# An mLSTM cell: the causal mask as a product in PSUM, the exponential straight from PSUM, the division folded into the norm

## The diff under test

The mask, which VectorE applied with a maximum, is now added in PSUM by a bf16 product of the identity with a 0/BIG matrix, one for each three heads. ScalarE takes the exponential per head straight from PSUM, with the column as its bias; the turned keys, which reuse those banks, wait for the exponential. VectorE takes mean and variance of the undivided sums, and adds LN_EPS times the squared denominator to the variance, so that the division falls away. The norm is six operations of ScalarE, with scale and bias per row, and VectorE's gating comes after the weighing of the next chunk's scores. The sums have two buffers. GpSimd makes two more constants.

```diff
@@ -1541,6 +1541,9 @@
                 cell = lambda i, n: flat[:, i * 784:i * 784 + ML_HEADS * n].rearrange("p (h d) -> p h d", h=ML_HEADS)
                 ex, S, kw, qC, state = cell(0, P), cell(1, P), cell(2, P), cell(3, HD), cell(4, HD)
                 hh = qmT[:, :, :].rearrange("p j s -> p (j s)")[:, 0:ML_HEADS * P].rearrange("p (h d) -> p h d", h=ML_HEADS)
+                qC = [qC, sb("qC_odd", [P, ML_HEADS, HD], at=ph)]
+                ident_bf, future_bf = sb("ident_bf", [P, P], BF16, at=ph), sb("future_bf", [P, P], BF16, at=ph)
+                floor6, shift6 = sb("floor6", [P, ML_HEADS], at=ph), sb("shift6", [P, ML_HEADS], at=ph)
                 den = sb("den", [P, ML_HEADS], at=ph)
                 stat6, mv6 = sb("stat6", [P, ML_HEADS, 6], at=ph), sb("mv6", [P, ML_HEADS, 2], at=ph)
                 std6 = sb("std6", [P, ML_HEADS], at=ph)
@@ -1633,6 +1636,12 @@
                         then(nc.gpsimd.affine_select(out=row_sel[:, :, :], in_=row_sel[:, :, :], compare_op=ALU.not_equal,
                                                      fill=1.0, base=0, pattern=[[-1, ML_HEADS], [0, P]], channel_multiplier=1))
                         then(nc.gpsimd.memset(v_aug[:, :, :, ML_DH:HD], 1.0))
+                        then(nc.gpsimd.memset(ident_bf[:, :], 0.0))
+                        then(nc.gpsimd.affine_select(out=ident_bf[:, :], in_=ident_bf[:, :], compare_op=ALU.not_equal,
+                                                     fill=1.0, base=0, pattern=[[-1, P]], channel_multiplier=1))
+                        then(nc.gpsimd.memset(future_bf[:, :], 0.0))
+                        then(nc.gpsimd.affine_select(out=future_bf[:, :], in_=future_bf[:, :], compare_op=ALU.is_ge,
+                                                     fill=BIG, base=0, pattern=[[1, P]], channel_multiplier=-1))
                         nc.gpsimd.memset(decay_out[:, :], 0.0).then_inc(consts, 1)
 
                     @block.sync
@@ -1832,7 +1841,8 @@
 
                 cell_phase(ph, locals_of=dict(qT=qT, kT=kT, v_aug=v_aug, ogate=ogate, row_sel=row_sel, cols=cols, top_row=top_row,
                                               ex=ex, S=S, kw=kw, qC=qC, state=state, den=den, stat6=stat6, mv6=mv6, std6=std6,
-                                              decay=decay, hh=hh))
+                                              decay=decay, hh=hh, ident_bf=ident_bf, future_bf=future_bf, floor6=floor6,
+                                              shift6=shift6))
 
         def cell_phase(ph, locals_of):
 
@@ -1840,9 +1850,11 @@
             qT, kT, v_aug, ogate, row_sel, cols, top_row = (d[n] for n in ("qT", "kT", "v_aug", "ogate", "row_sel", "cols", "top_row"))
             ex, S, kw, qC, state, den = (d[n] for n in ("ex", "S", "kw", "qC", "state", "den"))
             stat6, mv6, std6, decay, hh = (d[n] for n in ("stat6", "mv6", "std6", "decay", "hh"))
+            ident_bf, future_bf, floor6, shift6 = (d[n] for n in ("ident_bf", "future_bf", "floor6", "shift6"))
             HD = ML_DH + 1
             s = lambda n: sem("p5_" + n, ph)
-            spread, compared, exped, weighed = s("spread"), s("compared"), s("exped"), s("weighed")
+            spread, exped, weighed = s("spread"), s("exped"), s("weighed")
+            shifted, h_normed = s("shifted"), s("h_normed")
             k_turned, k_weighed, inter, intra, added = s("k_turned"), s("k_weighed"), s("inter"), s("intra"), s("added")
             updated, state_ready, var6, std_done = s("updated"), s("state_ready"), s("var6"), s("std_done")
             h_ready, h_turned, h_out, inter_read = s("h_ready"), s("h_turned"), s("h_out"), s("inter_read")
@@ -1863,9 +1875,12 @@
                         z = slice(c * P, (c + 1) * P)
                         if c:
                             pe.wait_ge(k_weighed, c)
-                        for h in range(ML_HEADS):
-                            last = nc.tensor.matmul(pair(0, P)[h // 3][:, h % 3, :], row_sel[:, h, :], top_row[:, z],
-                                                    start=True, stop=True)
+                        for i in range(2):
+                            nc.tensor.matmul(pair(0, P)[i], ident_bf[:, :], future_bf[:, :].unsqueeze(1).broadcast_to([P, 3, P]),
+                                             start=True, stop=False)
+                            for j in range(3):
+                                last = nc.tensor.matmul(pair(0, P)[i][:, j, :], row_sel[:, 3 * i + j, :], top_row[:, z],
+                                                        start=False, stop=(j == 2))
                         last.then_inc(spread, 1)
                         if c:
                             pe.wait_ge(state_ready, c)
@@ -1873,7 +1888,7 @@
                             last = nc.tensor.matmul(pair(2, P)[h // 3][:, h % 3, :], kT[:, h, z], qT[:, h, z], start=True, stop=True)
                         last.then_inc(scored, 1)
                         if c < N_CHUNKS - 1:
-                            pe.wait_ge(compared, c + 1)
+                            pe.wait_ge(exped, c + 1)
                             for h in range(ML_HEADS):
                                 last = nc.tensor.transpose(pair(0, P)[h // 3][:, h % 3, :], kT[:, h, z], ident[:, :])
                             last.then_inc(k_turned, 1)
@@ -1929,17 +1944,33 @@
                             last.then_inc(h_out, 1)
 
                     def weights(c):
-                        act.wait_ge(compared, c + 1)
-                        nc.scalar.activation(ex[:, :, :], ex[:, :, :], ACT.Exp, scale=-1.0).then_inc(exped, 1)
+                        act.wait_ge(spread, c + 1)
+                        if c:
+                            act.wait_ge(weighed, c)
+                        for h in range(ML_HEADS):
+                            last = nc.scalar.activation(ex[:, h, :], pair(0, P)[h // 3][:, h % 3, :], ACT.Exp,
+                                                        bias=cols[:, c, C_COL + h:C_COL + h + 1], scale=-1.0)
+                        last.then_inc(exped, 1)
+
+                    def norm(c):
+                        act.wait_ge(shifted, c + 1)
+                        if c:
+                            act.wait_ge(h_turned, c)
+                        for h in range(ML_HEADS):
+                            last = nc.scalar.activation(hh[:, h, :], qC[c % 2][:, h, 0:ML_DH], ACT.Identity,
+                                                        bias=shift6[:, h:h + 1], scale=std6[:, h:h + 1])
+                        last.then_inc(h_normed, 1)
 
                     weights(0)
                     for c in range(N_CHUNKS):
                         if c < N_CHUNKS - 1:
                             weights(c + 1)
                         if c:
+                            norm(c - 1)
                             write_out(c - 1)
                         act.wait_ge(var6, c + 1)
-                        nc.scalar.activation(std6[:, :], mv6[:, :, 1], ACT.Sqrt, bias=eps_col[:, :]).then_inc(std_done, 1)
+                        nc.scalar.activation(std6[:, :], floor6[:, :], ACT.Sqrt).then_inc(std_done, 1)
+                    norm(N_CHUNKS - 1)
                     write_out(N_CHUNKS - 1)
 
                 @block.vector
@@ -1949,17 +1980,6 @@
                     V = nc.vector
                     three = lambda a, i: a[:, 3 * i:3 * i + 3, :]
                     col = lambda c, kind, i, w: cols[:, c, kind + 3 * i:kind + 3 * i + 3].unsqueeze(2).broadcast_to([P, 3, w])
-
-                    def compare(c):
-                        dve.wait_ge(spread, c + 1)
-                        if c:
-                            dve.wait_ge(weighed, c)
-                        for h in range(ML_HEADS):
-
-                            last = V.scalar_tensor_tensor(ex[:, h, :], pair(0, P)[h // 3][:, h % 3, :],
-                                                          cols[:, c, C_COL + h:C_COL + h + 1], future_big[:, :],
-                                                          ALU.subtract, ALU.max)
-                        last.then_inc(compared, 1)
 
                     def weigh_keys(c):
                         dve.wait_ge(k_turned, c + 1)
@@ -1979,18 +1999,19 @@
                         last.then_inc(weighed, 1)
 
                     def sums_and_state(c):
+                        acc = qC[c % 2]
                         if c:
                             dve.wait_ge(inter, c)
                             for i in range(2):
-                                last = V.tensor_tensor(three(qC, i), pair(6, HD)[i], col(c, W_COL, i, HD), ALU.mult)
+                                last = V.tensor_tensor(three(acc, i), pair(6, HD)[i], col(c, W_COL, i, HD), ALU.mult)
                             last.then_inc(inter_read, 1)
                             dve.wait_ge(inter_read, c)
                         dve.wait_ge(intra, c + 1)
                         for i in range(2):
                             if c:
```

(50 more changed lines are left out.)

## The computation

```python
    c_new = decay[..., None, None] * c_st + jnp.einsum('bhl,bhld,bhle->bhde', w, kc, vc)   # carried from chunk to chunk
    n_new = decay[..., None] * n_st + jnp.einsum('bhl,bhld->bhd', w, kc)
...
    causal = jnp.tril(jnp.ones((CHUNK, CHUNK), dtype=bool))
    d = jnp.where(causal, b[..., :, None] - b[..., None, :] + log_i[..., None, :], -jnp.inf)
    inter = b + m_prev[..., None]
    m_t = jnp.maximum(d.max(-1), inter)
    s = jnp.einsum('bhcld,bhcsd->bhcls', q, k) * jnp.exp(d - m_t[..., None])
    w_inter = jnp.exp(inter - m_t)
    num = (jnp.einsum('bhcls,bhcsd->bhcld', s, v)
           + w_inter[..., None] * jnp.einsum('bhcld,bhcde->bhcle', q, c_prev))
    den = s.sum(-1) + w_inter * jnp.einsum('bhcld,bhcd->bhcl', q, n_prev)
    h = num / jnp.maximum(jnp.abs(den), jnp.exp(-m_t))[..., None]
...
    mu = jnp.mean(h, axis=-1, keepdims=True)
    var = jnp.mean(jnp.square(h - mu), axis=-1, keepdims=True)
    h = ((h - mu) * lax.rsqrt(var + LN_EPS)).transpose(0, 2, 1, 3).reshape(nb, seq, MIX_W)
    h = (h * norm_g).astype(x.dtype)
    return jax.nn.sigmoid(o_gate) * h, q_mem
```

## The kernel as it stood

| | before |
|---|---|
| time, median of 3 runs (lowest to highest) | 1499.34 us (1498.43 to 1499.39) |
| time of the profiled execution | 1498.49 us |
| span in the profile | 1496.4 us |
| TensorE busy | 1359.4 us (91%) |
| VectorE busy | 504.0 us (34%) |
| ScalarE busy | 296.8 us (20%) |
| GpSimd busy | 58.8 us (4%) |
| mLSTM cell in the timeline | 884.8 to 950.5 us; the next phase's first work starts at 951.4 us |

### One profiled run, no edit

How to read it: one execution, slowest core, us unless ns; L and a number is a source line. 1 busy time by engine, 2 the same in 40 slices (tenths; PEclk the granted TensorE clock), 3 DMA queues, 4 the chain that set the end, 5 groups by cost and what they waited for, 6 DMA issues and landing times. The chain is left out here.

```text
span 1496.4 us, 16116 instructions
## 1 busy us (share of the span) xinstructions
PE 1359.4 (91%) x6588; PEld 725.3 (48%) x6590; DVE 504.0 (34%) x1032; ACT 296.8 (20%) x507; POOL 58.8 (4%) x74
## 2 busy tenths in 40 slices
PE   6999878999999999988899997598999999998985
PEld 5877764333333333325577876475333333333331
DVE  3264664122122122122534328665121222121221
ACT  3231351011011011011443213432010110110110
POOL 1000021000000000000000000012000000000000
PEclk9999998999999999999899998799999999999998
DMA  8320839999999999996122033238999999999994
GB/s 356 155 85 1 344 151 379 414 427 428 427 426 427 427 427 427 429 426 284 57 113 99 14 137 145 85 141 329 417 428 427 427 428 426 426 428 428 428 427 205
DMA packets 39627, 465.83 MB, mean 311 GB/s; under 512 B 6400, under 2 KB 6528, under 8 KB 12160
## 3 DMA queue, kind: packets, MB, share of 16 engines
q1 hardware_dynamic: 34656, 455.33, 72.6%
q0 software_dynamic: 4608, 8.40, 1.5%
q10 hardware_dynamic: 288, 1.05, 0.2%
HBM read 460.55 MB, written 12.58 MB: 316 GB/s over the span
## 5 line engine op out<-in xcount | busy, mean ns | idle before, releaser
L1031 PE MATMUL bank<-ring,xT 128*64 128x512 f32 x2048 | 462.3, 599 | 38.4 <-DMA ring<-in_w_pack 36.4
L1031 PEld LDWEIGHTS bank<-ring,xT 128*64 128x64 f32 x2048 | 143.0, 137 | 313.2 <-issue 260.0
L1070 PE MATMUL bank<-ring,pad 128*64 128x512 f32 x1024 | 234.3, 599 | 6.1 <-DVE pad L1248 3.2
L1238 DVE COPY xT<-bank 128x512 f32<-128x512 f32 x60 | 41.5, 692 | 434.6 <-PE bank L1017 434.6
L1070 PEld LDWEIGHTS bank<-ring,pad 128*64 128x64 f32 x1024 | 68.2, 136 | 162.3 <-issue 151.1
L1165 ACT ACTIVATE pad<-bank 128x256 f32<-128x256 f32 x64 | 24.6, 384 | 456.0 <-PE bank L1031 456.0
L1171 ACT COPY pad<-bank 128x512 f32<-128x512 f32 x64 | 37.5, 587 | 341.5 <-PE bank L1070 341.5
L1248 DVE COPY pad<-bank 128x256 f32<-128x256 f32 x64 | 27.0, 423 | 177.2 <-PE bank L1045 177.2
L1017 PEld LDWEIGHTS bank<-x_sb 128*128 128x128 f32 x480 | 58.1, 191 | 49.0 <-issue 47.1
L448 PE MATMUL bank<-x_half_hi,w_half_hi 128*128 128x512 f32 x160 | 64.2, 401 | 11.5 <-DVE x_half_lo L503 11.5
L1087 PE MATMUL bank<-pad,x_sb 64*128 64x512 f32 x256 | 72.3, 641 | 1.4 <-ACT pad L1171 1.4
(11 more groups left out here) (262 smaller groups left out, 1477.9 us busy)
## 6 DMA issues: line engine op xcount, KB each, us to landing
ring<-in_w_pack SPq DMA_DIRECT2D x190, 2048.0 KB, 28.1
ring<-in_mlstm_w_in SPq DMA_DIRECT2D x6, 2048.0 KB, 7.3
ring<-in_conv_slabs SPq DMA_DIRECT2D x6, 1536.0 KB, 10.4
ring<-in_w_out SPq DMA_DIRECT2D x2, 4096.0 KB, 12.0
ring<-in_w_kv_mem SPq DMA_DIRECT2D x2, 2048.0 KB, 25.9
ring<-in_w_pack SPq DMA_DIRECT2D x4, 1024.0 KB, 39.7
x_rows<-x_sb SPq DMA_DIRECT2D x6, 512.0 KB, 2.6
ring<-in_xT SPq DMA_DIRECT2D x4, 512.0 KB, 8.2
```

The source lines that it names most:

```text
L1031: last = nc.tensor.matmul(GU_BANK[e % 2][64 * f:64 * f + 64, :], xgT[e // 2 % 2][:, 4 * h + c, 64 * (e % 2):64 * (e % 2) + 64], gu[:, c, f ...
L1070: last = nc.tensor.matmul(Y_BANK[e % 2][64 * n:64 * n + 64, :], hidT[e % 2][:, c, 64 * f:64 * f + 64], dn[:, f, c, 512 * n:512 * n + 512], ...
L1238: V.tensor_copy(xgT[q % 2][:, 4 * h:4 * h + 4, :], o[:, :].rearrange("p (c r) -> p c r", c=4)).then_inc(xcopied, 1)
```

## Expected

The prediction took a loop over VectorE, TensorE and ScalarE to set the cell's pace. It summed 1499.3 + 2.7 (cell) + 1.0 (constants) = 1503.0 us and predicted 1502.8 us, range 1498.6 to 1506.0.

## On the chip

Slower: a run takes 0.59% more time than it did.

The change made the kernel slower: 1507.3 us (median of 5 runs, 1504.85 to 1509.66) against 1499.09 us (5 runs, 1496.49 to 1499.39), a ratio of 1.0059 with a 95% interval of 1.0044 to 1.0074, so 8.2 us. The profiled spans differ by 9.0 us (1505.4 against 1496.4).

The account below looks back on a forecast made before the run.

Parts of the forecast that it names:

- The late gating holds the write-out: Cell: gating after both weighings puts scores, turned keys and two 1.0 us weighings in the loop; state product 2 to 3.5 us later.
- In the middle chunk the loop keeps its length: Cell, middle chunk: after the later state product, the loop was to stay near 14.5 us.
- Six norms take 1.7 us, by the write-out's pace: Cell, ScalarE: six norms were to take about 1.7 us, priced by the write-out's 1.66 us for six.
- The last norm gains 0.5 us: Cell: the last norm, moved from VectorE to ScalarE, was to gain about 0.5 us.
- The first chunk is 0.6 us later: Cell, first chunk: turned keys wait for the exponential and the mask's products, about 0.6 us later, without overlap.
- Four more constants cost 1.0 us: Phase start: four more GpSimd operations of 128 columns ahead of the last constant TensorE awaits, +1.0 us, counted in full.
- The way to the other side: Cell: TensorE keeps its fast clock and freed VectorE time shortens two middle chunks by 2 us each, 1496.0 us; faster 0.11.

## Looking back

### Why the direction was right and the size wrong

I had forecast 1502.8 us, slower by 3.7 (2.7 in the cell and 1.0 for the constants; the 0.2 by which this forecast lies under their sum, 1503.0, was not worked out); the kernel took 1507.3 us, slower by 8.2. The main cause of the loss is the cell, which took 71.30 us instead of 65.95: the gated result of the previous chunk comes too late into a loop (gating, turning, write-out, product with the state, sums). The step of the forecast that failed is the one that left out ScalarE's queue: that in the middle chunk the loop keeps its length (it took 15.86 us instead of 14.48). The sizes of the constants and of the norm were too small besides. Two parts of the change hold it back side by side: VectorE's gating now stands behind the weighing of the next keys and scores, and the norm that it needs now runs on ScalarE. With the gating put back alone, the cell from the second chunk's sums to its end took 46.92 us instead of 50.55; with the norm put back on VectorE alone 46.73; with both 40.32, and the kernel then took 1495.82 us, faster than before. Of the 10.2 us that both win, 1.34 are a product with the state that ran at a faster clock (1.61 us instead of 2.95). The mask product and the exponential are a gain: alone, with their constants out of the way, they took 1496.16 us against 1499.08. The folded division was not run alone.

- **The late gating holds the write-out** (forecast: the product with the state comes 2 to 3.5 us later in the second chunk). Right: that chunk took 16.89 us instead of 13.71 (3.18 more), and 13.36 with the gating put back.
- **In the middle chunk the loop keeps its length** (forecast: near 14.5 us). Wrong: 15.86 us instead of 14.48. I had looked at VectorE's order and not at ScalarE's. In the third chunk no keys are turned, and the gating waits for a norm that stands behind the six exponentials in ScalarE's queue: the shift was there at 930.24 us, the norm ran from 931.87 to 934.29 us. Putting the gating earlier changed nothing here (15.88 us); norm and gating back together gave 13.03 us.
- **Six norms take 1.7 us, by the write-out's pace.** This term was mis-sized: they took 2.42 us; one norm has a length of 495 ns against 374 for a write-out, and neighbours overlap. The write-out has one operand that is a value per row and reads PSUM; the norm has two and reads SBUF. With the second operand left out a norm took 410 ns. The Trainium skill ("ScalarE: Activation LUTs", "What ACT_TABLE_LOAD costs") states about 93 ns for each such operand; by that, as an estimate, six norms would take about 0.6 us more than my 1.7. The trace is near it, with 84 ns. The Trainium skill ("Perfetto Trace Analysis", "Optimizing Scalar/DVE Operations") gives ScalarE an access overhead of about 93 ns on SBUF and 51 on PSUM, as engine-busy times, and calls profiled lengths about twice that. The trace's difference in profiled length is 35 ns, near the plain difference of these figures (42 ns) and not its double.
- **The last norm gains 0.5 us.** Wrong: the end became 0.22 us longer (17.80 against 17.58). Two of ScalarE's norms lie there one after the other, with VectorE idle 2.48 us before each gating; with the norm on VectorE the end took 15.51 to 15.81 us.
- **The first chunk is 0.6 us later.** The number came out, 0.57 us, but by luck: the mask product and the exponential alone cost 1.40 us there, and 0.8 us came back because without the division VectorE's work up to the variance is shorter (2.51 us in the changed kernel, 3.33 with mask product and exponential alone), which I had not counted here.
- **Four more constants cost 1.0 us.** In series, as said, but mis-sized: TensorE's wait went from 5.78 to 8.04 us. I had scaled the select of 768 columns (0.86 us) down by its columns; those of 128 columns took 0.63 and 0.82 us, and two memsets of 0.20 us and the gaps between came on top. With the constants written after the awaited one the wait was back at 5.77 us and the cell began 167.8 us after the phase's first GpSimd operation instead of 170.8. The total time of that kernel, 1506.91 us, did not resolve the difference.
- **The way to the other side** (a shorter loop at the fast clock, 1496.0 us) did not come in the changed kernel. It came in part with norm and gating both put back: in the second chunk the product with the state ran in 1.61 us instead of 2.95 (in the third still in 2.95), and the kernel took 1495.82 us. With either put back alone it took 2.95 us in the second chunk.

The sum: +3.18 in the second chunk, +1.38 in the third, +0.57 and +0.22 around them, +2.26 for the constants make 7.6 us of the 9.0 by which the profiled spans differ. The other 1.4 us lie between the first product and the cell (0.65), behind the cell (0.64) and ahead of the phase (0.1); they are of the size by which runs of one kernel differ, and their cause is open. The forecast fell short of the 9.0 us by 5.3: 1.4 for the third chunk, 1.3 for the constants, 0.7 for the end, about 0.5 in the second chunk, and these 1.4.

### What to carry to other kernels

When work moves from the busiest engine to an idle one, draw the loop that sets the pace and ask for each of its links when its input is ready, on both engines: here VectorE lost 15 us of work and the cell grew by 5.35 us, because the moved norm queued behind other work and the link after it was put behind two others. Undo suspected parts one by one and together: each alone gave 3.6 to 3.8 us, both gave 10.2, since the two held the same result side by side, and in a small part because a product then ran at a faster clock. Price a moved operation by a row with the same operands and source, not by one of the same shape.

### What the runs showed of the hardware

- In one kernel a ScalarE operation on 128x128 f32 took 375 ns with one per-row operand from PSUM, 410 with one from SBUF, and 494 with two from SBUF. Six in a row took 1.66 us (one operand, PSUM) and 2.42 us (two operands, SBUF).
- A GpSimd select took 0.86 us for 768 f32 columns on 6 partitions, and 0.63 and 0.82 us for 128 bf16 columns on 128 partitions. Behind the awaited constant, beside the first casts and subtractions of the weights, the one of 0.63 us took 1.30 us.
- The same first chunk of the cell ran in 20.75 us at a mean granted clock of 0.92 and in 22.53 us at 0.77, in kernels that do not differ there. What sets which is open.
